# Gathers of 128 rows in two column halves, residual rows one bank at a time, and four smaller moves at the ends

## The diff under test

The gathered rows are stored in three DRAM tensors, columns 0 to 1023, 1024 to 1919 and the last 128, and each gather takes 128 rows; places 96 to 127 hold index 0. The low columns have a semaphore of their own. The first gather is now two DMAs that stand ahead of the store of the last 128 columns. The residual is added one bank at a time, in four turns that begin four half pieces later, and the next gather waits for the fourth; the turns of the row matrix and of the second spread pair move back. For the last group ScalarE's table load stands behind its first copy, the two engines take the banks in turns, and VectorE scales 1280 columns in place of 1024. SyncE in place of GpSimd waits for the last row stores. Hunks that only declare a semaphore or serve a path that these inputs don't take are left out.

```diff
@@ -41,6 +41,7 @@
 NE = NG * EPG
 FM = FF // P
 CAP = 96
+LAST_SCALE = 1280
 ES = 64
 WINDOWS = (2, 3, 5)
 EPS = 1e-6
@@ -90,8 +91,8 @@
 SPREAD = 4
 ASSIGN_AT = [DOWN_AT[EPG * g + 1] for g in range(NG - 1)]
 META_AT = [DOWN_AT[EPG * g + 1] + 2 for g in range(NG - 1)]
-ROWS_AT = [DOWN_AT[EPG * g + 1] + 6 for g in range(NG - 1)]
-RESIDUAL_AT = [DOWN_AT[EPG * g + 1] + 4 for g in range(NG)]
+ROWS_AT = [DOWN_AT[EPG * g + 2] + 15 for g in range(NG - 1)]
+RESIDUAL_AT = [DOWN_AT[EPG * g + 1] + 8 for g in range(NG)]
 FIRST_ROWS = 12
 SPREAD_AT = [(None, None), (4, 8)]
 for _g in range(NG):
@@ -99,11 +100,12 @@
     SPREAD_AT += [(_d + 11, _d + 13), (_d + 15, _d + 17)]
     if _g + 1 < NG:
         _d = DOWN_AT[EPG * _g + 2]
-        SPREAD_AT += [(_d + 3, _d + 5), (_d + 7, _d + 9)]
+        SPREAD_AT += [(_d + 5, _d + 7), (_d + 9, _d + 11)]
 
 
 X1_PARTS = [(0, 4), (4, 8), (8, 12), (12, 15)]
 LAST = (KT - 1) * P
+HALF = D // 2
 
 
 T_LRU = 0
@@ -329,7 +331,7 @@
     assert here[0] <= at_ring
     here[0] = at_ring
     raw += [sb(f"raw{s}", [P, 2048]) for s in range(8, 13)] + raw_h + raw_x1
-    xs = sb("xs", [CAP, D])
+    xs = sb("xs", [P, D])
     at_yo = here[0]
     yo = sb("yo", [CAP, D])
     gain = sb("gain", [CAP, D])
@@ -345,7 +347,8 @@
     actT = sb("actT", [P, FM, ES])
     here[0] = at_prow
     y32 = sb("y32", [P, 2, 512])
-    here[0] += 2 * 2048 + FM * ES * 4
+    sqy = sb("sqy", [CAP, 2, 512])
+    here[0] += FM * ES * 4
     end3 = here[0]
     assert max(end1, end2, end3) <= nc.sbuf_usable_end, (end1, end2, end3, nc.sbuf_usable_end)
 
@@ -365,9 +368,11 @@
     up_v = expert_w_up[0].rearrange("e (s p k) n -> p e s k n", p=P, k=2)
     dn_v = expert_w_down[0].rearrange("e (k p) n -> p e k n", p=P)
 
-    x1_rows = nc.dram_tensor("x1_rows", (T, LAST), F32, kind="Internal").ap()
+    x1_low = nc.dram_tensor("x1_low", (T, HALF), F32, kind="Internal").ap()
+    x1_high = nc.dram_tensor("x1_high", (T, LAST - HALF), F32, kind="Internal").ap()
     x1_tail = nc.dram_tensor("x1_tail", (T, P), F32, kind="Internal").ap()
-    x1_v = x1_rows.rearrange("(f p) d -> p f d", p=TB)
+    x1_low_v = x1_low.rearrange("(f p) d -> p f d", p=TB)
+    x1_high_v = x1_high.rearrange("(f p) d -> p f d", p=TB)
     x1_tail_v = x1_tail.rearrange("(f p) d -> p f d", p=TB)
 
     def chan(a):
@@ -578,6 +584,7 @@
                     sp.wait_ge(lg_ps, 1)
                     sp.wait_ge(x1_out, 16 * len(X1_PARTS) + 16)
                     sp.wait_ge(token_ps, 2)
+                    sp.wait_ge(xs_low_in, 16)
                     sp.wait_ge(xs_in, 16)
                 elif n >= LEAD:
                     sp.wait_ge(eh_done, 2 * BEFORE[n] + 2)
@@ -605,6 +612,7 @@
                     again(first, width)
                     first += NG * width
                 sp.wait_ge(eh_done, HALF_N + 24 * EPG * NG * sum(WINDOWS))
+            sp.wait_ge(y_out, 32 * NG)
 
 
         @block.gpsimd
@@ -685,13 +693,24 @@
             pool.dma_start(x1[TAIL:TB, 2, :], x_sample[0]).then_inc(x_again, 16)
             for first, last in X1_PARTS:
                 pool.wait_ge(x1_ready, last)
-                pool.dma_start(x1_v[:, :, first * P:last * P], x1[:, :, first * P:last * P]).then_inc(x1_out, 16)
-
-            def rows_in(column, parts=(0, 1)):
-
-                for c in parts:
-                    pool.indirect_dma_start((xs[:, 0:LAST], xs[:, LAST:])[c], None, (x1_rows, x1_tail)[c],
-                                            bass.IndirectOffsetOnAxis(ap=idx[0:CAP, column, 2:3], axis=0),
+                c = slice(first * P, last * P)
+                if last * P <= HALF:
+                    pool.dma_start(x1_low_v[:, :, c], x1[:, :, c]).then_inc(x1_out, 16)
+                else:
+                    c_high = slice(first * P - HALF, last * P - HALF)
+                    pool.dma_start(x1_high_v[:, :, c_high], x1[:, :, c]).then_inc(x1_out, 16)
+
+            def rows_in(column, tail=True):
+
+                pool.indirect_dma_start(xs[:, 0:HALF], None, x1_low,
+                                        bass.IndirectOffsetOnAxis(ap=idx[:, column, 2:3], axis=0),
+                                        bounds_check=T - 1, oob_is_err=False).then_inc(xs_low_in, 16)
+                pool.indirect_dma_start(xs[:, HALF:LAST], None, x1_high,
+                                        bass.IndirectOffsetOnAxis(ap=idx[:, column, 2:3], axis=0),
+                                        bounds_check=T - 1, oob_is_err=False).then_inc(xs_in, 16)
+                if tail:
+                    pool.indirect_dma_start(xs[:, LAST:], None, x1_tail,
+                                            bass.IndirectOffsetOnAxis(ap=idx[:, column, 2:3], axis=0),
                                             bounds_check=T - 1, oob_is_err=False).then_inc(xs_in, 16)
 
             def rows_out(column):
@@ -703,14 +722,14 @@
 
             pool.wait_ge(x1_out, 16 * len(X1_PARTS))
             pool.wait_ge(token_ready, 1)
-            rows_in(0, (0,))
+            rows_in(0, False)
             pool.wait_ge(x1_ready, KT)
             pool.dma_start(x1_tail_v, x1[:, :, LAST:]).then_inc(x1_out, 16)
             pool.wait_ge(x1_out, 16 * len(X1_PARTS) + 16)
             for g in range(NG):
                 if g + 1 < NG:
                     pool.wait_ge(token_ready, g + 2)
-                    pool.wait_ge(xs_free, g + 1)
+                    pool.wait_ge(xs_free, 4 * (g + 1))
                     rows_in(g + 1)
                 pool.wait_ge(idx_ready, g + 1)
                 pool.wait_ge(yo_ready, 4 * (g + 1))
@@ -1007,14 +1025,17 @@
             def square_bank(g, nb):
 
                 a.wait_ge(sum_ps, 2 * EPG * (g + 1) - 1 + nb // 2)
-                a.activation(yo[:, 512 * nb:512 * (nb + 1)], out4[nb][0:CAP, :], ACT.Square,
+                if g + 1 == NG and nb % 2:
+                    a.wait_ge(scaled_ready, 4 * g + nb)
+                out = yo[:, 512 * nb:512 * (nb + 1)] if g + 1 < NG else sqy[:, nb % 2, :]
+                a.activation(out, out4[nb][0:CAP, :], ACT.Square,
                              accum_out=ssqy[:, g, nb:nb + 1]).then_inc(sqy_ready, 1)
 
-            def scale_half(g):
+            def scale_rest(g, c):
 
                 a.wait_ge(scaled_ready, 4 * (g + 1))
                 a.wait_ge(root_ready, g + 1)
-                a.activation(yo[:, 1024:], yo[:, 1024:], ACT.Copy, scale=rmsy[:, g, 2:3]).then_inc(yo_ready, 2)
+                a.activation(yo[:, c:], yo[:, c:], ACT.Copy, scale=rmsy[:, g, 2:3]).then_inc(yo_ready, 2)
 
             def gate_act(e):
 
@@ -1062,7 +1083,7 @@
                             square_bank(g, nb)
                     if t == full + 3:
                         finish_root(g, g)
-                        scale_half(g)
+                        scale_rest(g, D // 2)
                 if t == FIRST_ROWS:
                     rows(0, bank[4])
                 for g in range(NG - 1):
@@ -1075,12 +1096,12 @@
             a.wait_ge(sum_ps, 2 * (NE - 1))
             for h in range(2):
                 y_last(h)
+                if h == 0:
+                    a.activation(warm[:, 3:4], eps_t[:, :], ACT.Sqrt)
                 for nb in (2 * h, 2 * h + 1):
                     square_bank(NG - 1, nb)
-                if h == 0:
-                    a.activation(warm[:, 3:4], eps_t[:, :], ACT.Sqrt)
             finish_root(NG - 1, NG - 1)
-            scale_half(NG - 1)
+            scale_rest(NG - 1, LAST_SCALE)
 
             a.wait_ge(routed, 1)
             n = a.value_load(cnt_i[0:1, 0:1], min_val=0, max_val=T + ES)
@@ -1423,7 +1444,7 @@
             def spread(dst, k, first=0, count=EPG):
 
                 c = 2 * P * (k // 2) + k % 2
-                return pe.matmul(dst.rearrange("p (e s) -> p e s", e=count), xs[:, c:c + 2 * P - 1:2],
+                return pe.matmul(dst.rearrange("p (e s) -> p e s", e=count), xs[0:CAP, c:c + 2 * P - 1:2],
                                  R[:, first:first + count, 0, :].bitcast(F32),
                                  start=True, stop=True, skip_group_check=True)
 
@@ -1434,8 +1455,10 @@
                 elif q % 2 and q > 1:
                     pe.wait_ge(outA, q)
                 if q % SPREAD == 0 and c == 0:
+                    pe.wait_ge(xs_low_in, 16 * (q // SPREAD) + 16)
+                    pe.wait_ge(R_ready, q // SPREAD + 1)
+                if q % SPREAD == 1 and c == 0:
                     pe.wait_ge(xs_in, 32 * (q // SPREAD) + 16)
-                    pe.wait_ge(R_ready, q // SPREAD + 1)
                 if q == 1 and c == 1:
                     pe.wait_ge(last_ready, 1)
                 dst = spread_bank(q, c)
@@ -1443,10 +1466,10 @@
                     ins = spread(dst[:, P * kk:P * (kk + 1)], 8 * (q % 2) + 4 * c + kk, 2 * (q // 2 % 2), 2)
                 ins.then_inc((spreadB_ps, spreadA_ps)[c], 1)
 
-            def residual(first):
-
-                for nb in range(4):
-                    ins = pe.matmul(out4[nb][0:CAP, :], ident[0:CAP, 0:CAP], xs[:, nb * 512:(nb + 1) * 512],
```

(42 more changed lines are left out.)

## The program it belongs to

```python
NORM_EPS = 1e-6
def rmsnorm(x, g):
    return x * lax.rsqrt(jnp.mean(x * x, axis=-1, keepdims=True) + NORM_EPS) * g

def hmoe(h, wg, bg, ws, bs, wu, wd):              # wu (16, 2048, 1024), wd (16, 512, 2048), float32
    g_logits = h @ wg + bg                        # one of 4 groups for each row
    p_g, g_idx = top1(softmax(g_logits))
    sub = jnp.einsum('nd,gde->nge', h, ws) + bs
    e_w, e_idx = top2(sub[g_idx])                 # two of the group's 4 experts
    combine = one_hot(4 * g_idx + e_idx) * softmax(e_w) * p_g
    out = 0
    for e in range(16):
        gate, up = jnp.split(h @ wu[e], 2, axis=-1)
        out = out + combine[:, e:e + 1] * ((silu(gate) * up) @ wd[e])
    return out

x = x + mixed @ w_o                               # x1 in the kernel
x = x + hmoe(rmsnorm(x, norm2_g), ...)
return rmsnorm(x, final_norm_g)
```

## Where the time went without the edit

| what | value |
|---|---|
| median of three runs | 1689.62 us |
| the profiled execution: its time, its span | 1688.18 us, 1686.3 us |
| TensorE busy over the span | 1612.1 us (96%) |
| moved by DMA from 1300 to 1340 us | 421 GB/s |
| moved by DMA from 1375 to 1415 us, with one gather in it | 400 GB/s |
| TensorE busy from 1300 to 1340 us; from 1620 to 1660 us | 40.00 us; 34.47 us |
| SyncE's wait for the store of the last 128 columns of x1 (L581) | 6.9 us |
| issue of a gather to its landing: least, median, most | 6.3, 10.7, 11.6 us |
| last scatter issued; end of the span | 1679.11 us; 1686.3 us |

### Its profile

One profiled execution on the slowest core, in us unless ns is written; L12 is line 12 of the kernel. 1 busy time (PEld: TensorE's weight loads), 2 busy tenths in 40 slices (PEclk: granted clock), 3 DMA queues, 4 the chain that ended last, 5 costly groups with the idle time before them and its releaser, 6 DMA issues. The chain is left out here.

```text
span 1686.3 us, 27794 instructions
## 1 busy us (share of the span) xinstructions
PE 1612.1 (96%) x10850; PEld 1298.2 (77%) x10850; DVE 720.0 (43%) x1071; ACT 644.2 (38%) x1110; POOL 138.8 (8%) x189
## 2 busy tenths in 40 slices
PE   5999999999999999999999999999999999899895
PEld 4999999999999999999999999999733333233221
DVE  4888886444445455455454444544210110110101
ACT  6666665333344444444443333544211211211202
POOL 1644441000000000000000000000000000000000
PEclk9999999999999999999999999999999999999998
DMA  9465556566756556546478566795899999999995
GB/s 211 125 164 161 151 161 181 151 168 177 192 146 189 142 143 189 150 133 188 86 203 217 150 169 189 206 298 179 310 421 370 421 402 421 421 400 421 421 421 219
DMA packets 405256, 399.00 MB, mean 237 GB/s; under 512 B 20400, under 2 KB 378144, under 8 KB 380160
## 3 DMA queue, kind: packets, MB, share of 16 engines
q1 hardware_dynamic: 392320, 383.05, 69.5%
q0 software_dynamic: 2432, 10.18, 2.1%
q10 hardware_dynamic: 10432, 4.79, 1.1%
HBM read 388.48 MB, written 13.43 MB: 238 GB/s over the span
## 5 line engine op out<-in xcount | busy, mean ns | idle before, releaser
L1168 PE MATMUL bank<-hH,wH 128*128 128x288 f32 x1792 | 536.6, 299 | 6.2 <-ACTq L803 2.8
L1626 DVE TENSOR_TENSOR wL<-ring,wH 128x1024 fp32r<-128x1024 f32 x320 | 387.8, 1229 | 356.1 <-ACT wH L740 348.5
L740 ACT ACTIVATE wH<-ring 128x1024 fp32r<-128x1024 f32 x320 | 335.5, 1058 | 519.8 <-PE bank L1170 447.1
L1169 PE MATMUL bank<-hL,wH 128*128 128x288 f32 x1792 | 529.2, 295 | 0.0
L1170 PE MATMUL bank<-hH,wL 128*128 128x288 f32 x1792 | 528.7, 295 | 0.0
L1168 PEld LDWEIGHTS bank<-hH,wH 128*128 128x128 f32 x1792 | 337.6, 188 | 13.6 <-issue 7.0
L1169 PEld LDWEIGHTS bank<-hL,wH 128*128 128x128 f32 x1792 | 337.7, 188 | 0.3
L1170 PEld LDWEIGHTS bank<-hH,wL 128*128 128x128 f32 x1792 | 337.4, 188 | 0.0
L1400 PE MATMUL bank<-raw,hgs 128*64 128x512 f32 x1024 | 244.2, 601 | 21.6 <-DMA raw<-in_expert_w_up 15.4
L1400 PEld LDWEIGHTS bank<-raw,hgs 128*64 128x64 f32 x1024 | 66.3, 136 | 160.2 <-issue 103.8
L1168 PE MATMUL bank<-oH,wH 128*128 128x288 f32 x512 | 150.7, 294 | 0.5 <-DVE oL L1723 0.5
(11 more groups left out here) (311 smaller groups left out, 1480.7 us busy)
## 6 DMA issues: line engine op xcount, KB each, us to landing
raw<-in_expert_w_up SPq DMA_DIRECT2D x128, 1024.0 KB, 26.8
ring<-in_w_in SPq DMA_DIRECT2D x112, 1024.0 KB, 6.4
raw<-in_expert_w_down SPq DMA_DIRECT2D x64, 1024.0 KB, 27.0
ring<-in_w_pb SPq DMA_DIRECT2D x16, 1024.0 KB, 9.0
ring<-in_w_pa SPq DMA_DIRECT2D x16, 1024.0 KB, 9.2
ring<-in_w_o SPq DMA_DIRECT2D x16, 1024.0 KB, 6.2
cK<-in_cache_k SPq DMA_DIRECT2D x16, 256.0 KB, 2.8
cV<-in_cache_v SPq DMA_DIRECT2D x16, 256.0 KB, 3.3
```

The costliest lines, as they stand in the source:

```text
L740: a.activation(wH[2 * (slot % 2) + half][:, :, :], ring[slot][:, 8 * half:8 * half + 8, :], ACT.Copy).then_inc(hi_ready, 1)
L1168: pe.matmul(dst, hi, rH[:, k, :], start=(k == 0), stop=False)
L1169: pe.matmul(dst, hi, rL[:, k, :], start=False, stop=False)
L1626: v.tensor_tensor(lo[:, :, :], ring[slot][:, 8 * half:8 * half + 8, :], hi[:, :, :].bitcast(F32), ALU.subtract).then_inc(lo_ready, 1)
```

## On the chip

New time over old: 0.9973, so close to no change.

The changed kernel took 1683.39 us (median of 8 runs, 1682.15 to 1684.5) against 1688.03 us for the kernel before in the same rounds (8 runs, 1686.9 to 1689.7): a ratio of 0.9973 with a 95% interval of 0.9964 to 0.9982, or 4.6 us less.

What follows compares the result with a forecast made beforehand. The prediction took the expert weight transfers, some 421 GB/s from about 1209 us, to bound the kernel. Gathers minus 4.1, start plus 1.2, end minus 1.0 sum to minus 3.9 us: 1685.7 us, range 1681.0 to 1692.0.

Steps and rivals of the forecast that it cites:

- What bounds the kernel: From about 1209 us weight transfers at some 421 GB/s set the end; TensorE waits for weights until the last pieces.
- The gathers: Three gathers inside the weight stream, 128 rows each: 6.0 us given back, 1.9 us for more bytes, minus 4.1 us.
- The seven slices: One-microsecond slices of a gather's dip, put at 1272 to 1279 us, 308 to 388 GB/s, summing to 2.0 us below 420.
- The inference behind it: The 96-row gain load dips while 128-row weight pieces beside it don't, so the 96-row shape is the cause.
- The rival: A gather costs by its rows: each 3.9 us becomes 5.2, about 1693.7 us in all; slower had chance 0.17.
- The start: At the stream's start SyncE waits for the last 128 columns' store, now behind two gathers: plus 1.2 us.
- The end: Last group: table load off the path and the other split of the last scaling, together minus 1.0 us.
- the table load: At the end it leaves the path; the second copy had waited about 0.8 us after its matmuls.
- the other split of the last scaling: At the end of the kernel, the changed split of the last scaling gives 0.2 us.
- the wait of SyncE in place of GpSimd: At the end, SyncE waiting for the last row stores was taken to gain nothing.

## Afterwards

### Why the prediction was right, and where it missed

The main cause of the measured outcome is the shape of the gathers: a gather of 96 rows slowed the weight stream by about 2 us beyond its own bytes, and one of 128 rows doesn't. With 128-row gathers alone, and nothing else of the change, the kernel took 1683.61 us against 1688.2 (ratio 0.9975, 0.9965 to 0.9984), and the stretch of the weight stream, from SyncE's fetch after the row stores to the last weight matmuls, shrank by 4.02 us. With 96 rows put back into the changed kernel, that stretch took 463.42 us, as in the kernel before (463.43).

So the 128 rows alone give nearly all of the gain: 1683.61 us, against 1683.39 with the whole change. The rest of the change wins 2.0 us at the end; 0.7 us of it go at the start, and the stretch came out 0.8 us longer than with the 128 rows alone. That it gains anything in sum is not shown.

- **What bounds the kernel.** The forecast held that the weight transfers set the end, at some 421 GB/s with a queue that never runs dry, so that time saved in them reaches the end. That was right: the gathers changed alone, with TensorE's work as before, brought the last matmuls 4.02 us closer to the fetch. One step was read wrongly: it said that TensorE waits for weights from about 1209 us on. In the kernel before its first wait for a weight piece stands at 1434 us. Until then it works on pieces that landed ahead, so what the transfers lose at 1270 us shows on TensorE only after that. With the gain row loaded into 128 partitions too, which took its dip away, the next gather came 69.62 us after the fetch, as without that (69.59), but the last matmuls 3.2 us sooner.
- **The gathers.** The forecast took the dip in the rate for the shape's fault, since the gain load, also of 96 rows, dipped as well, and summed 6.0 us given back and 1.9 us for more bytes to minus 4.1. (The seven slices that it summed for the dip lie at 1273 to 1280 us, one later than it said; their 2.0 us are right.) Measured: minus 4.02 with the 128 rows alone, minus 3.25 in the whole change, minus 3.6 in a second kernel that differs from it only in who waits at the end. The mechanism was right. In the first 430 us after the fetch the size was near as well: SyncE's queue moved 1.60 MB more in the whole change, 3.8 us, and 1.69 MB, 4.0 us, with the 128 rows alone, so the halves and the later turns cost at most some 0.2 us there. What else is missing, 0.5 us, was lost in the last 40 us, where the stream runs out (14.69 MB in place of 14.90). The forecast had no term for that; the second kernel lost 0.1 us there (14.85 MB), so most of it is spread between executions.
- **The inference behind it.** That the gain load's dip has the same cause was argued from two dips of like shape. It was tested: the gain row loaded into 128 partitions shows no dip, and the stream's stretch is 3.2 us shorter again.
- **The rival.** A cost by rows, whatever their number, would have made each gather cost 5.2 us and the kernel 1693.7 us. It falls: with 128 rows the forty microseconds with the second or the third gather in them moved 419 to 421 GB/s.
- **The start.** Plus 1.2 us was forecast for the store of the last 128 columns, which now stands behind two gathers; the fetch that waits for it moved by 0.71. The store was issued 1.4 us later against the first gather, but landed 0.7 us faster. The step that failed is that a store's landing time was carried over unchanged. With the two gathers at 96 rows the fetch moved by 0.06 us only (6.61 us after the first gather in place of 6.55), and the store landed in 4.2 us in place of 5.4. In all three traces it landed 0.2 to 0.4 us behind the gather issued ahead of it, so its landing went with the gather's and not with its own issue.
- **The end.** Minus 1.0 us was forecast: 0.8 for the table load, 0.2 for the other split of the last scaling. Up to the first scatter 0.73 us were gained. At the second copy, which had waited for the table load, it was 0.80 us; behind it 0.07 us were lost, so the split and the banks in turns gained nothing that shows. That the wait of SyncE in place of GpSimd was put at nothing, without a reason, was the step that failed most: from the last scatter to the end it gained 1.27 us, since GpSimd's closing drain of 2 us stood behind the wait and now runs beside the landing. With the wait put back on GpSimd it took 7.27 us again from the last scatter to the end, against 5.92.

In sum, forecast minus 4.1, plus 1.2 and minus 1.0, which is minus 3.9; traced minus 3.25, plus 0.71 and minus 2.0, which is minus 4.5, with 0.84 us on the other side before the change acts; timed minus 4.6. That the difference came out near the forecast is in part luck: the stretch fell 0.85 us short of its term, while the start came 0.5 us and the end 1.0 us better than theirs, most of it by the wait that was forgotten. Of the 2.3 us between the forecast time of 1685.7 us and the measured 1683.39, 1.6 lie in its base, 1689.62 us from three runs, where eight runs have 1688.03.

### What to carry to other kernels

Beside a stream that loads 128 partitions and keeps all DMA engines busy, look for short falls of the rate at transfers laid out over fewer partitions (96 is the one number that was tried here): the engines' busy share stays the same in them, so only MB in a stretch shows the loss. Try such a transfer over 128 partitions; here the added bytes cost 1.9 us and the shape 6.0. Places that are skipped spare the bytes, but that it made this kernel faster is not shown. At the end of a program, let an engine with a short closing drain (SyncE's took 0.01 us) wait for the last stores, and let GpSimd run out early.

### What the runs showed of the hardware that was not expected

- A transfer laid out over 96 partitions slows the packets of other queues too: in eight microseconds beside a 96-row gather the weight queue ran at 20.0 GB/s for an engine, beside a 128-row one at 25.9, at equal shares of the engines' time (71.4% and 70.3%). The Trainium skill's page "DMA: Bandwidth & Descriptors", section "The descriptor swizzle", states that in a transfer to 128 partitions each DMA engine writes to one port of the on-chip memory. The traces agree so far as 128-partition transfers beside each other keep 419 to 420 GB/s; that 96 places make engines meet at a port would fit, but no run here shows a port. The partitions that are written are not the reason by themselves: rows landing in the same 96 partitions, from a list of 128 places of which 32 are skipped, left the rate at 420 GB/s.
- Scatters of rows out of 96 partitions show no such loss: in the kernel before the stream kept 421 GB/s from 1340 to 1380 us with two scatters in it. Only transfers into the on-chip memory that were laid out over 96 partitions dipped.
- GpSimd's closing drain took 1.95 us in the kernel before and 5.25 us where it started beside the last scatters, and ended 1.1 us behind SyncE's wait (1682.35 against 1681.2 us). In the changed kernel it still sets the end of the span (1682.6 us).
